# A gating unit normalised on ScalarE out of PSUM, with the norm weight and the bias applied after the mix

**Profile.** How to read it: one execution, slowest core, us unless ns; L and a number is a source line. 1 busy time by engine, 2 the same in 40 slices (tenths; PEclk the granted TensorE clock), 3 DMA queues, 4 the chain that set the end, 5 groups by cost and what they waited for, 6 DMA issues and landing times.

```text
span 1819.3 us, 28813 instructions; the slowest of 8 cores (1795.4 to 1819.3 us)
## 1 busy us (share of the span) xinstructions
PE 1635.1 (90%) x9064; PEld 799.2 (44%) x9064; DVE 913.2 (50%) x1677; ACT 688.3 (38%) x1599; POOL 319.5 (18%) x329
## 2 busy tenths in 40 slices
PE   3359899999987999999995888999998999999997
PEld 1134434455543444444443343445554444444443
DVE  1388552356653344444478865335665444444455
ACT  0372222366751322222287322336665322222244
POOL 2000130033421101100044004002343101010035
PEclk9669878899988999999998889999998999999998
DMA  9960230300057716133095310330005404042155
GB/s 150 218 126 1 25 50 1 47 1 1 2 98 105 88 19 82 22 37 48 8 252 188 53 22 4 50 47 1 1 2 93 59 1 51 9 59 30 18 178 204
DMA packets 103526, 111.50 MB, mean 61 GB/s; under 512 B 7818, under 2 KB 92298, under 8 KB 103376
## 3 DMA queue, kind: packets, MB, share of 16 engines
q0 software_dynamic: 84592, 61.19, 26.3%
q1 hardware_dynamic: 18788, 48.49, 8.1%
HBM read 151.06 MB, written 19.78 MB: 94 GB/s over the span
## 4 chain that ended last, share of the span: by engine, by line
PE 77%; DVE 7%; issue 6%; ACT 4%; DMA 4%; POOL 1%; another core or an unknown queue 1%; DVEq 0%; ACTq 0%; POOLq 0%; SPq 0%
PE bank L346 68%; DMA arena<-ada_w 3%; PE bank L568 2%; DVE arena L997 1%; DVE arena L956 1%; PE bank L486 1%; PE bank L545 1%; DVE arena L1039 1%; PE bank L547 1%; PE bank L485 1%; ACT arena L667 1%; DVE arena L960 1%; PE bank L553 1%; PE bank L582 1%
## 5 line engine op out<-in xcount | busy, mean ns | idle before, releaser
L346 PE MATMUL bank<-arena 128*128 128x512 bf16 (+3 forms) x7296 | 1443.7, 359 | 49.5 <-DMA arena<-ada_w 41.0
L346 PEld LDWEIGHTS bank<-arena 128*128 128x128 bf16 (+2 forms) x7296 | 642.6, 100 | 799.0 <-issue 167.1
L1173 DVE TENSOR_TENSOR arena<-bank,arena 128x512 f32<-128x512 f32 (+1 forms) x240 | 142.7, 598 | 318.0 <-PE bank L346 302.9
L844 ACT ACTIVATE arena<-bank 128x512 f32<-128x512 f32 (+1 forms) x240 | 125.1, 522 | 440.1 <-DVE arena L1180 215.2
L1291 POOL TENSOR_SCALAR arena<-arena 128x256 bf16<-128x256 f32 x120 | 108.6, 922 | 44.5 <-DVE arena L1129 44.5
L1337 POOL TENSOR_TENSOR arena<-arena 128x1024 f32<-128x1024 f32 (+1 forms) x34 | 79.9, 2350 | 153.6 <-DVE arena L1213 134.2
L1264 POOL DMA_DIRECT2D arena<-w_in x22 | 19.6, 893 | 481.8 <-PE bank L346 481.8
L1073 DVE TENSOR_TENSOR arena<-arena,bank 128x512 bf16<-128x512 bf16 (+1 forms) x80 | 46.0, 593 | 80.1 <-ACT bank L750 80.1
L418 PE MATMUL bank<-arena 128*128 128x128 bf16 (+1 forms) x272 | 28.4, 269 | 55.8 <-ACT arena L683 47.4
L750 ACT ACTIVATE bank<-bank 128x512 f32<-128x512 f32 (+1 forms) x80 | 39.4, 508 | 99.9 <-PE bank L346 99.9
L1249 POOL DMA_DIRECT2D arena<-w_oa x8 | 6.1, 764 | 376.4 <-PE bank L346 376.4
(11 more groups left out here) (125 smaller groups left out, 1389.3 us busy)
## 6 DMA issues: line engine op xcount, KB each, us to landing
arena<-w_in POOLq DMA_DIRECT2D x22, 1024.0 KB, 18.1
arena<-xin SPq DMA_DIRECT2D x32, 512.0 KB, 13.6
arena<-ada_w POOLq DMA_DIRECT2D x12, 1024.0 KB, 22.8
arena<-w_in POOLq DMA_DIRECT2D x24, 512.0 KB, 15.8
x1s<-arena SPq DMA_DIRECT2D x16, 512.0 KB, 13.5
arena<-x1s SPq DMA_DIRECT2D x16, 512.0 KB, 6.3
y<-arena SPq DMA_DIRECT2D x16, 512.0 KB, 3.8
arena<-w_oc POOLq DMA_DIRECT2D x8, 512.0 KB, 9.1
```

Source lines behind the costliest of these rows:

```text
L346: ins = pe.matmul(out, lhsT=lhs(k), rhs=rhs(k), start=(k == 0), stop=(k == n - 1))
L844: act.activation(out=gsg[i][:, 0:Wd], in_=banks[bank("M.g", l, dm, bi, i)][:, 0:Wd], func=AF.Sigmoid).then_inc(*ev("act_M", "M.sig", l, dm ...
L1173: dve.tensor_tensor(out=t_, in0=p, in1=gsg[i][:, 0:Wd], op=ALU.mult).then_inc(*ev("dve_M", "M.mul", l, dm, bi, i))
```

**Timings so far.**

| what | value |
| --- | --- |
| time, median of 3 runs (range) | 1804.39 us (1802.07 to 1804.65) |
| the profiled execution's own time | 1821.6 us |
| its span on the slowest core (all cores) | 1819.3 us (1795.4 to 1819.3) |
| TensorE busy, matmuls | 1635.1 us (90%) x9064 |
| VectorE busy | 913.2 us (50%) x1677 |
| ScalarE busy | 688.3 us (38%) x1599 |
| GpSimd busy | 319.5 us (18%) x329 |
| TensorE's share of the chain that ended last | 77% |
| granted TensorE clock, mean of the profiled core | 0.933 |

**Reference program.**

```python
# per layer; a, g_a, u, v_b, g_b, q, k, v_c, g_c, z_lr, g_m are the columns of z
h = rmsnorm(x, pre_g) * (1.0 + scale) + shift
z = h @ w_in
# A, pooling: 4 groups of 128 channels, windows 2/4/8/16, state_pool holds the 15 rows before the sample
d = trailing_mean(a, window) - a
y_a = (einsum('btgc,gcd->btgd', d, pool_w) * pool_scale) * silu(g_a)
# B, gating unit on chunks of 128 rows (L = 64 for the sample), 4 groups of 128 channels
vn = layernorm(v_b, norm_g)                      # (v - mean) * rsqrt(var + eps) * norm_g, over 512 channels
s = einsum('gij,bnjgc->bnigc', tril(w_s), vn) + b_s[g, i]
y_b = (u * s) * silu(g_b)
# C, gated linear attention -> y_c
m = sum_i sigmoid(g_m_i) * (y_i @ w_o_i)
x = x + gate * rmsnorm(m @ w_out, post_g)
# outputs: x of prompt and sample, the last 15 rows of a, the attention states, vn of the sample rows
```

**Modification.** In stage B the normalised rows are written straight from PSUM by one ScalarE operation (scale 1/std, bias -mean/std) instead of a VectorE pass to `vt` and a GpSimd multiplication by the norm weight. The mix is done on rows without that weight. The weight (now one value per channel, `sgug_c`) and the bias (broadcast over the channels, `sgub_bc`) are applied by a VectorE operation that takes the mixed rows out of PSUM, where ScalarE copied them before; the four one-row matmuls that added the bias go away. u is computed ahead of s. The sample's normalised rows, an output, are made separately in `vs`. In stage A the sample block is the second of the five blocks and has buffers of its own (`abS`), the last two pooling products are issued behind the first two v tiles of stage B, and VectorE and ScalarE no longer wait for the store of the pool rows before stage B.

```diff
         WT = rc([128, 4, 128], BF16)
         pscale = rc([128, 4], F32)
         sgug_bc = rc([128, 512], F32)
         glag_bc = rc([128, 256], F32)
-        sgub_b = rc([1, 512], BF16)
+        sgub_bc = rc([128, 512], F32)
+        sgug_c = rc([128, 4], F32)
         wa2a = rc([128, 512], F32)
         e16 = rc([128, 1], F32)
...
@@ -242,6 +242,7 @@
 
         r = Region(arena, MT_O, CO_O)
         abuf = [r([128, 527], F32) for _ in range(4)]
+        abS = [r([128, 79], F32) for _ in range(4)]
         tA = [r([128, 527], F32) for _ in range(3)]
         dT = [r([128, 512], BF16) for _ in range(4)]
...
 
         r = Region(arena, MT_O, CO_O)
         vnb = r([128, 17, 512], BF16)
...
 
+        AORD = (0, 4, 1, 2, 3)
+
...
             for _, s, it in steps(20, (2, 0)):
                 if s is None:
                     continue
-                bi, g = divmod(it, 4)
+                bi, g = AORD[it // 4], it % 4
...
@@ -446,48 +450,54 @@
                     b = fill(pe, "main", ("A.g", l, it), ("A.silu", l, it))
                     mm8(pe, banks[b][:, 0:Wd], lambda k: wg[:, k, gs], lambda k: hT[:, k, c0:c0 + Wd]).then_inc(
                         *ev("pe_A", "A.full.g", l, it))
-                else:
-                    pe.wait_ge(*at("A.d", l, it))
-                    if it == 0:
-                        pe.wait_ge(*at("poolw", l))
-                    b = fill(pe, "main", ("A.y", l, it), ("A.y", l, it))
-                    pe.matmul(banks[b][:, 0:Wd], lhsT=pool_wb[:, g, :], rhs=dT[it % 4][:, 0:Wd], start=True,
-                              stop=True).then_inc(*ev("pe_A", "A.full.y", l, it))
-                    if bi in (3, 4) and g == 3:
-                        b = fill(pe, "main", ("A.o", l, bi), ("A.orow", l, bi))
-                        for gg in range(4):
-                            ins = pe.transpose(out=banks[b][0:15, gg * 128:(gg + 1) * 128],
-                                               in_=abuf[gg][:, Wd:Wd + 15], identity=ident_f)
-                        ins.then_inc(*ev("pe_A", "A.full.o", l, bi))
+                elif it < 18:
+                    pe_A_y(pe, l, it)
+
+        def pe_A_y(pe, l, it):
+            bi, g = AORD[it // 4], it % 4
+            c0, Wd, tl = BLOCKS[bi]
+            pe.wait_ge(*at("A.d", l, it))
+            if it == 0:
+                pe.wait_ge(*at("poolw", l))
+            b = fill(pe, "main", ("A.y", l, it), ("A.y", l, it))
+            pe.matmul(banks[b][:, 0:Wd], lhsT=pool_wb[:, g, :], rhs=dT[it % 4][:, 0:Wd], start=True,
+                      stop=True).then_inc(*ev("pe_A", "A.full.y", l, it))
+            if bi in (3, 4) and g == 3:
+                ab = abuf if bi == 3 else abS
+                b = fill(pe, "main", ("A.o", l, bi), ("A.orow", l, bi))
+                for gg in range(4):
+                    ins = pe.transpose(out=banks[b][0:15, gg * 128:(gg + 1) * 128],
+                                       in_=ab[gg][:, Wd:Wd + 15], identity=ident_f)
+                ins.then_inc(*ev("pe_A", "A.full.o", l, bi))
 
         def pe_B(pe, l):
             wv, wu, wg = W[l, "vb"], W[l, "u"], W[l, "gb"]
             pe.wait_ge(*at("w", l, "vb"))
             for t in range(NTILE):
                 c0, R = TILES[t]
-                b = fill(pe, "main", ("B.v", l, t), ("B.vt", l, t))
+                b = fill(pe, "main", ("B.v", l, t), ("B.vn", l, t) if t < 16 else ("B.vs", l))
                 mm8(pe, banks[b][0:R, :], lambda k: hT[:, k, c0:c0 + R], lambda k: wv[:, k, :]).then_inc(
                     *ev("pe_B", "B.full.v", l, t))
+                if t in (0, 1):
+                    pe_A_y(pe, l, 18 + t)
             pe.wait_ge(*at("WT", l))
-            pe.wait_ge(*at("sgub", l))
             pe.wait_ge(*at("w", l, "u"))
             pe.wait_ge(*at("w", l, "gb"))
             for it in range(20):
                 bi, g = divmod(it, 4)
                 c0, Wd, tl = BLOCKS[bi]
                 gs = slice(g * 128, (g + 1) * 128)
+                b = fill(pe, "main", ("B.u", l, it), ("B.t", l, it))
+                mm8(pe, banks[b][:, 0:Wd], lambda k: wu[:, k, gs], lambda k: hT[:, k, c0:c0 + Wd]).then_inc(
+                    *ev("pe_B", "B.full.u", l, it))
                 if g == 0:
                     pe.wait_ge(*at("B.vn", l, tl[-1]))
                 b = fill(pe, "main", ("B.s", l, it), ("B.s", l, it))
                 for i, t in enumerate(tl):
                     R = TILES[t][1]
-                    o = banks[b][:, i * 128:i * 128 + R]
-                    pe.matmul(o, lhsT=vnb[0:R, t, gs], rhs=WT[0:R, g, 0:R], start=True, stop=False)
-                    ins = pe.matmul(o, lhsT=ones_b[0:1, :], rhs=sgub_b[0:1, g * 128:g * 128 + R], start=False, stop=True)
+                    ins = pe.matmul(banks[b][:, i * 128:i * 128 + R], lhsT=vnb[0:R, t, gs], rhs=WT[0:R, g, 0:R],
+                                    start=True, stop=True)
                 ins.then_inc(*ev("pe_B", "B.full.s", l, it))
-                b = fill(pe, "main", ("B.u", l, it), ("B.t", l, it))
-                mm8(pe, banks[b][:, 0:Wd], lambda k: wu[:, k, gs], lambda k: hT[:, k, c0:c0 + Wd]).then_inc(
-                    *ev("pe_B", "B.full.u", l, it))
                 b = fill(pe, "main", ("B.g", l, it), ("B.silu", l, it))
                 mm8(pe, banks[b][:, 0:Wd], lambda k: wg[:, k, gs], lambda k: hT[:, k, c0:c0 + Wd]).then_inc(
...
             for _, s, it in steps(20, (2, 0)):
                 if s is None:
                     continue
-                bi, g = divmod(it, 4)
+                bi, g = AORD[it // 4], it % 4
                 c0, Wd, tl = BLOCKS[bi]
                 if s == 0:
+                    ab = (abuf if bi < 4 else abS)[g]
                     if it == 0:
                         act.wait_ge(*at("A.zero", l, 3))
-                    if it >= 4:
-                        act.wait_ge(*at("A.tail", l, it - 4))
-                    if it == 16:
-                        act.wait_ge(*at("A.full.o", l, 3))
+                    if bi in (1, 2, 3):
+                        act.wait_ge(*at("A.tail", l, bi - 1, g))
                     act.wait_ge(*at("A.full.a", l, it))
-                    act.activation(out=abuf[g][:, 15:15 + Wd], in_=banks[bank("A.a", l, it)][:, 0:Wd],
+                    act.activation(out=ab[:, 15:15 + Wd], in_=banks[bank("A.a", l, it)][:, 0:Wd],
                                    func=AF.Copy).then_inc(*ev("act_A", "A.copied", l, it))
                     act.wait_ge(*at("A.full.g", l, it))
                     if it >= 4:
@@ -710,35 +719,37 @@
                                    func=AF.Silu).then_inc(*ev("act_A", "A.silu", l, it))
                 elif bi in (3, 4) and g == 3:
                     act.wait_ge(*at("A.full.o", l, bi))
-                    if bi == 4:
-                        act.wait_ge(*at("A.pool", l, 3))
+                    if bi == 3:
+                        act.wait_ge(*at("A.pool", l, 4))
                     act.activation(out=orow[0:15, :], in_=banks[bank("A.o", l, bi)][0:15, :], func=AF.Copy).then_inc(
                         *ev("act_A", "A.orow", l, bi))
 
         def act_B(act, l):
-            act.wait_ge(*at("A.pool", l, 4))
-            for t in range(NTILE):
+            act.wait_ge(*at("A.full.o", l, 3))
+            act.wait_ge(*at("A.y", l, 19))
+            for _, s, t in steps(NTILE, (1, 0)):
+                if s is None:
+                    continue
                 c0, R = TILES[t]
                 st = stB[t % 3]
-                act.wait_ge(*at("B.var", l, t))
-                act.activation(out=st[0:R, 8:9], in_=st[0:R, 7:8], func=AF.Ln, bias=epsc[0:R, :]).then_inc(
-                    *ev("act_B", "B.ln", l, t))
-                act.wait_ge(*at("B.ln", l, t))
-                act.activation(out=st[0:R, 8:9], in_=st[0:R, 8:9], func=AF.Exp, scale=-0.5).then_inc(
-                    *ev("act_B", "B.rstd", l, t))
-                if t == 16:
-                    act.wait_ge(*at("B.vg", l))
-                    act.activation(out=vnb[0:R, t, :], in_=vt[t % 2][0:R, :], func=AF.Copy).then_inc(
-                        *ev("act_B", "B.vn", l, t))
+                if s == 0:
+                    act.wait_ge(*at("B.var", l, t))
+                    act.activation(out=st[0:R, 8:9], in_=st[0:R, 7:8], func=AF.Ln, bias=epsc[0:R, :]).then_inc(
+                        *ev("act_B", "B.ln", l, t))
+                    act.wait_ge(*at("B.ln", l, t))
+                    act.activation(out=st[0:R, 8:9], in_=st[0:R, 8:9], func=AF.Exp, scale=-0.5).then_inc(
+                        *ev("act_B", "B.rstd", l, t))
+                else:
+                    act.wait_ge(*at("B.nmr", l, t))
+                    act.activation(out=vnb[0:R, t, :], in_=banks[bank("B.v", l, t)][0:R, :], func=AF.Identity,
+                                   scale=st[0:R, 8:9], bias=st[0:R, 9:10]).then_inc(*ev("act_B", "B.vn", l, t))
+            act.wait_ge(*at("A.pool", l, 3))
             for it in range(20):
```

(75 more changed lines are left out.)

**Outcome.** The kernel now needs 2.5% less time.

The changed kernel took 0.9753 of the time of the kernel before, 95% interval 0.9729 to 0.9776: with 1804.24 us before, 1759.7 us, 44.6 us less. Some of its runs had the cores of one die at a lower clock and were longer; the ratio is taken without those.

What follows compares the result with a forecast made beforehand. The prediction took TensorE to bound the kernel. Bias matmuls (about 20 us), rows of v (7 us) and the pooling stage's end (6 us) sum to 33 us, less 3 us for the clock: 1774 us, range 1760 to 1790.

Steps and rivals of the forecast that it cites:

- the gain from the rows of v: Gating stage, both layers: VectorE starts at once and loses a pass to ScalarE, recovering 7 of 8.8 us of TensorE idle time.
- The bias products: Gating loop, both layers: dropping four one-row bias matmuls saves about 0.59 us per full iteration, about 20 us in all.
- The order of the blocks: End of pooling stage: small block in the middle, last two products behind large matmuls, saving 6 of 12 us of waits.
- The clock: Whole kernel: denser TensorE work may be granted less clock, so 3 us are taken off the gain.
- its way to no gain: Clock near 0.8 in both layers' gating stages and behind, costing some 30 us, giving 1805 us; chance of same time 0.03.

**Why the prediction was wrong.**

The prediction gave 1774 us (1760 to 1790) and 30 us of gain, faster with a chance of 0.94. The direction was right. The kernel took 1759.7 us, 44.6 us less than before: just outside the range, with half as much gain again as forecast.

The main cause of the gain, as the largest effect of one part, is the removal of the four one-row bias products from each iteration of the gating loop. With such products alone put back into the changed kernel, the time rose by 24.7 us, and the iteration from 3.68 to 4.73 us. The second is the pass that normalises v: on VectorE again, it cost 19.8 us. The step of the prediction that failed is the gain from the rows of v, put at 7 us: the pass alone gave 19.8 us.

- **The bias products: right mechanism, mis-sized term.** The prediction took the eight small products' 1.18 us as eight equal parts and so 0.59 us an iteration, about 20 us. Measured were 1.05 us an iteration. The one-row products slowed the mixes between which they stood, from 0.055 to 0.16 us, and the sixteen large matmuls next to them by 0.11 us. With 128-row products in their place the eight started every 0.055 us; with the one-row products behind the mixes an iteration took 4.11 us. It is the change between the shapes that costs, about 0.10 us each time: 4 x 0.055 + 8 x 0.10 = 1.0 us. Of 33.6 us at the steady pace, 24.7 us showed in the time, since without them TensorE runs into VectorE at the start of the loop. The Trainium skill, "TensorEngine Tiling (Array Packing)", Key Properties, says that a change of tiling mode (which rows and columns the array is divided into) drains TensorE. If a one-row product counts as another mode, that fits the 0.10 us at each change here; no run shows which mode it was given. The page "TensorE: Matmul & The Clock Gate" of the Trainium skill, Part 3, says in its list that a weight load overlaps running matmuls only when the row groups differ, and in the paragraph above it that a load into the background weight buffer is pulled ahead too. The trace fits the second and not the first: the mixes, all of 128 rows, start 0.055 us apart although each loads weights of its own in 0.098 us, and their loads begin 0.2 us ahead of the first mix, while large matmuls run. The load of a one-row product began 0.15 us after the mix ahead of it had started, together with the product. Where the list and the measurement differ, the measurement decides.

- **The v rows: the step that failed by the most.** The prediction counted TensorE's idle time in one stretch of each layer, 8.8 us, and expected 7 us of it. The pass alone was worth 19.8 us. Two things were left out. The profiled core was one of two with a clock of 0.80 in the first layer's gating stage, where slower matmuls left fewer stalls; the other six had 0.95 to 0.97. In the 42 us read there TensorE was idle for 2.5 us, on those six for 6.0 to 7.6 us. On core 3, one of those six, TensorE waited 13.6 us for the pass in the two layers together, up to some 18 us after the loop's start. And the granted clock fell to 0.66 after the stalls, so that sixteen matmuls took 5.30 us, not 3.63 us. The prediction also said that the new loop fits within the matmuls: it takes 1.94 us a tile against 1.73 us, and the backlog still costs a stall of 2.8 us and a clock of 0.81 to 0.85 for 10 us in the first layer. That VectorE began late, held by the store of the pool rows, was part of the forecast's reason, and it has no share that shows. With VectorE held again and the last pooling products no longer deferred, the kernel was 6.3 us slower, but on core 3 TensorE had no stall over 0.3 us on the v tiles then; in the first layer it waited 3.65 us, not 0.20 us, ahead of the last pooling product. No run separates the two.

- **The order of the blocks: wrong side.** The prediction counted 6 us of gain for the small block in the middle together with the deferred products. With the sample block last and the rest as changed, the kernel was 6.3 us faster (0.9718 of the time before; its interval overlaps the changed kernel's a little). Deferring the last two products does the work: on core 3 TensorE's waits ahead of pooling products were 10.3 and 10.5 us in the two layers before, 11.7 and 11.3 us with the block in the middle and nothing deferred (VectorE held for the store as well), 8.3 and 8.2 us with both, and 7.5 and 7.5 us with the block last and the products deferred. The small block in the middle exposes a wait of 4.17 us for VectorE that costs 2.74 us at the end, and the clock is near 0.5 for some 10 us behind it, in part under large matmuls. By the times, the block's place cost 6.3 us, and the deferral, with VectorE's early start, gave 6.3 us.

- **The clock: wrong side.** The prediction took off 3 us for denser work at a lower clock, and its way to no gain was a clock near 0.8 in both layers. In the changed kernel all eight cores had 0.98 or more in both layers' gating stages. The Trainium skill, "TensorE: Matmul & The Clock Gate", says to avoid idle gaps between bursts of matmuls, as the clock falls after them. The trace agrees most plainly behind the wait of 4.17 us, with 0.50 and 0.52. It also shows 0.66 behind a row of shorter stalls, none over 1.23 us, before, and 0.81 to 0.85 behind those of 0.94 and 1.86 us after.

The four effects, measured by undoing parts of the changed kernel, are 24.7 + 19.8 + 6.3 - 6.3 = 44.5 us. That this meets the 44.6 us is partly luck, as effects taken one at a time overlap, the smaller two are hardly clear of the noise, and the later start of the first layer, 1.2 to 5.7 us on the eight cores, is not among them. Its cause, most likely the loads that the change adds, was not tried.

**What to carry to other kernels.**

A bias added by one-row matmuls between full-row ones is paid twice, in its own time and in its neighbours': read the distance between starts, not the busy time, and if such products must stay, put them in a row behind the others. When stalls are counted, do it on a core whose clock was not lowered, and add what the granted clock loses behind them. A small block placed between large ones brings the engine that lags behind to light; work that can be deferred behind large matmuls hides it.

**What the runs showed that was not expected.**

- A 128x128 product next to a one-row product started 0.16 us after the one before, and among its like every 0.055 us. Eight of 128 rows took a third of the time (0.44 us) of four of 128 rows and four of one row in turn (1.27 us).
- Changing from 128 rows to one row and back, once an iteration, took 0.10 us each way.
- After about 18 us of stop and go at full clock the granted clock fell to 0.66 on core 3, and TensorE was back at 1.00 some 15 us later; VectorE did the same seven operations in 3.08 us of each 5 us at either clock.
